# Thirteen narrow unread products before the rank sums become six wide ones on alternate column halves

**Trace summary.** One profiled execution on the slowest core, in us unless ns is written; L12 is line 12 of the kernel. 1 busy time (PEld: TensorE's weight loads), 2 busy tenths in 40 slices (PEclk: granted clock), 3 DMA queues, 4 the chain that ended last, 5 costly groups with the idle time before them and its releaser, 6 DMA issues.

```text
span 1450.0 us, 20301 instructions
## 1 busy us (share of the span) xinstructions
PE 1415.3 (98%) x6451; PEld 1086.9 (75%) x6451; DVE 1215.9 (84%) x1001; ACT 971.7 (67%) x703; POOL 510.8 (35%) x318
## 2 busy tenths in 40 slices
PE   6999989999999999999999999999999999999996
PEld 3466554778888888888888888888888888888873
DVE  5633367699999999999999999999999999999985
ACT  2245750277777777777777777777777777777762
POOL 4401124143333444444444333433443433444001
PEclk9999999999999999999999999999999999999998
DMA  7221136489999999999999999999999999999943
GB/s 256 86 62 56 43 127 243 189 337 366 375 380 379 381 389 384 383 380 378 387 380 387 375 384 387 384 380 383 387 376 374 379 371 380 382 381 376 358 137 129
DMA packets 85741, 459.32 MB, mean 317 GB/s; under 512 B 11852, under 2 KB 26450, under 8 KB 36562
## 3 DMA queue, kind: packets, MB, share of 16 engines
q1 hardware_dynamic: 75198, 431.92, 75.7%
q0 software_dynamic: 9072, 24.39, 7.2%
q10 hardware_dynamic: 1444, 2.66, 0.7%
HBM read 443.92 MB, written 23.66 MB: 322 GB/s over the span
## 4 chain that ended last, share of the span: by engine, by line
PE 78%; DVE 1%; DVEq 0%; issue 0%; ACT 0%; ACTq 0%
PE banks L1814 72%; PE banks L1783 2%; PE banks L1789 2%; PE banks L1850 1%; PE banks L1918 1%; PE banks L1796 0%; PE banks L1923 0%; DVE raw L1748 0%; PE banks L1777 0%; DVE glu_lin L1614 0%; DVE raw L1744 0%; DVEq L1618 0%; ACT hi L1395 0%; DVE glu_lin L1620 0%; ACT raw L1479 0%
## 5 line engine op out<-in xcount | busy, mean ns | idle before, releaser
L1579 DVE TENSOR_TENSOR lo<-raw,hi 128x2048 fp32r<-128x2048 f32 x383 | 863.5, 2288 | 68.5 <-ACT hi L1395 66.7
L1395 ACT ACTIVATE hi<-raw 128x2048 fp32r<-128x2048 f32 x382 | 729.6, 1919 | 243.3 <-PE banks L1814 243.3
L1814 PE MATMUL banks<-hi,x_hi 128*128 128x512 f32 x1040 | 285.2, 395 | 2.8 <-DVE glu_lin L1614 1.5
L1814 PE MATMUL banks<-lo,x_hi 128*128 128x512 f32 x1040 | 278.9, 389 | 0.0
L1814 PE MATMUL banks<-hi,x_lo 128*128 128x512 f32 x1040 | 278.9, 389 | 0.0
L1499 POOL TENSOR_SCALAR sel<-cst,rank_e 128x128 bf16<-128x128 f32 x120 | 216.7, 1817 | 127.8 <-issue 127.8
L1814 PEld LDWEIGHTS banks<-lo,x_hi 128*128 128x128 f32 x1040 | 195.2, 188 | 41.3
L1814 PEld LDWEIGHTS banks<-hi,x_lo 128*128 128x128 f32 x1040 | 195.2, 188 | 41.2
L1814 PEld LDWEIGHTS banks<-hi,x_hi 128*128 128x128 f32 x1040 | 190.4, 188 | 39.8 <-issue 3.5
L1519 POOL DMA_INDIRECT acc_dram<-ye,dst_row x31 | 50.0, 1612 | 363.8 <-ACT ye L1416 363.8
L1814 PE MATMUL banks<-hi,a_hi 128*128 128x512 f32 x496 | 156.2, 396 | 0.0
(11 more groups left out here) (279 smaller groups left out, 1193.8 us busy)
## 6 DMA issues: line engine op xcount, KB each, us to landing
raw<-in_w_exp_in SPq DMA_DIRECT2D x256, 1024.0 KB, 7.6
raw<-in_w_exp_out SPq DMA_DIRECT2D x128, 1024.0 KB, 7.0
raw<-in_w_in SPq DMA_DIRECT2D x9, 1024.0 KB, 7.9
raw<-in_w_out SPq DMA_DIRECT2D x4, 1024.0 KB, 5.0
x<-in_x SPq DMA_DIRECT2D x4, 512.0 KB, 6.3
h_dram<-x SPq DMA_DIRECT2D x4, 512.0 KB, 3.8
bias_in<-bias_dram SPq DMA_DIRECT2D x128, 3.0 KB
raw<-acc_dram SPq DMA_DIRECT2D x4, 512.0 KB, 5.9
```

The lines of the kernel that those rows point to most:

```text
L1395: act.activation(hi[:, c0 % PARTS, :], raw[:, ring_slot(c0), :], ACT.Copy).then_inc(hi_done, 1)
L1579: dve.tensor_tensor(lo[:, c0 % PARTS, :], raw[:, ring_slot(c0), :], w_hi.bitcast(F32), ALU.subtract).then_inc(lo_done, 1)
L1814: last = pe.matmul(psum[:, bank + n, :], s[:, k, :], w[:, at:at + 512], start=(first and m == 0 and new), stop=(closes and m == steps - 1 ...
```

**Timings so far.**

- Median of 3 runs: 1451.02 us (1450.99 to 1451.56)
- Span of the profiled execution: 1450.0 us
- TensorE (PE) busy: 1415.3 us, 98%
- VectorE (DVE) busy: 1215.9 us, 84%
- ScalarE (ACT) busy: 971.7 us, 67%
- GpSimd (POOL) busy: 510.8 us, 35%
- L1814, the experts' products, share of the chain that ended last: 72%

**Reference program.**

```python
def moe_ffn(h, w_router, b_router, w_exp_in, b_exp_in, w_exp_out, b_exp_out):
    ...
    logits = (x2 @ w_router + b_router).astype(jnp.float32)
    top_val, top_idx = lax.top_k(logits, TOP_K)
    gates = jax.nn.softmax(top_val, axis=-1)
    flat_e = top_idx.reshape(-1)
    order = jnp.argsort(flat_e)
    ...
    y = lax.map(expert_block, (row_tok.reshape(n_blocks, MOE_BLOCK), block_e)).reshape(n_rows, d)
    y = y * row_gate[:, None].astype(y.dtype)
    out = jax.ops.segment_sum(y, row_tok, num_segments=t)
```

**Change tried.** The thirteen fp32 products of a 128x128 identity with 128 columns of ones, all into bank 0, are replaced by six fp32 products with 512 moving columns and 64 stationary columns. They go in turn to partitions 0 to 63 of bank 0 and to partitions 64 to 127 of bank 1, three to each. Their results are not read either; the rank sums write bank 1 anew.

```diff
+                def keep_halves():
+
+                    for _ in range(3):
+                        for h in range(2):
+                            pe.matmul(psum[64 * h:64 * h + 64, h, :], ident[:, 0:64], cst[:, 0:512], start=True, stop=True)
+
...
                 keep_busy(4)
                 route(3)
-                keep_busy(13)
+                keep_halves()
 
                 pe.wait_ge(hot_ready, 1)
```

**Forecast.** The bound was a TensorE-VectorE chain before a full expert loop. Fillers of 3.17 us give way to six overlapping products of 3.0 us, ending about when hot_b is there: likeliest sum 0 to 0.2 us, 1451.2 us, range 1450.6 to 1453.6.

**Effect.** The kernel needs nearly the same time, 0.39% more.

| | before | after |
|---|---|---|
| Median of 3 runs | 1451.02 us | 1457.44 us (1456.58 to 1457.94) |
| Ratio to before, 95% interval | | 1.0039 (1.0026 to 1.0053) |
| Span of the profiled execution | 1450.0 us | 1456.2 us |
| Instructions of all engines | 20301 | 20273 |

The account below looks back on a forecast made before the run.

Parts of the forecast that it names:

- The fillers' length: Before the expert loop: six wide products overlap by column halves, 3.0 us instead of 5.2, ending at 281.7 us.
- The rank sums wait for VectorE: Before the expert loop: hot_b starts at 281.56 us, takes 0.29, and releases the rank sums at 281.91.
- Whatever moves the rank sums moves the end by as much: From rank sums to kernel end: sel0, x products and a full TensorE loop follow; likeliest shift 0 to 0.2 us.
- The other side that the prediction named: First expert's x products: half-used columns lower the clock, 4.73 us double, plus 2.0 us serial fillers: 1457.7 us; slower 0.17.

**Why the prediction was wrong.**

- **The fillers' length: right.** The forecast was that products on alternate column halves overlap and take about 3.0 us, where one after the other they would take 5.2. They took 2.80 us and ended 0.43 us before the rank sums' input was ready, so in the profiled execution the change cost nothing where it was made. The argument for it was weaker than the outcome: it set four bf16 bias products, 0.39 us together, beside one instruction of an fp32 product. A nearer measure is the expert loop's own instructions of the same 512 columns, 48 in 11.12 us or 0.23 each; four of those would be 0.93 us one after the other, so the reading that parts of the array overlap stands.
- **The rank sums wait for VectorE: right for the changed kernel.** They start 0.26 us later than before, and the products ahead of the change are as much later. It did not hold in the run with 28 instructions of tiny products added: its clock was at the lower level there, the half-width products took 4.49 us, and the rank sums waited for them and the tiny ones.
- **"Whatever moves the rank sums moves the end by as much": this step failed.** It took the path behind the rank sums as fixed but for a shift. The shift was 0.26 us and arrived at the end of the expert loop as 0.26 us; the other 6 us came in behind the loop. The sum had no term for the instructions that the change takes out of TensorE's stream.
- **The main cause.** The change takes 28 instructions out of TensorE's program ahead of a branch that skips unused code after the expert loop. The code that the branch jumps to had then not been fetched: its 16 KB packet started 3.15 us after the branch, where before it had started 1.6 us ahead of it. The branch took 5.5 us instead of 0.8, TensorE stood still for 2.6 us, the granted clock fell from 1.00 to the lower level, and the bias and residual products that followed lost another 3.4 us. With six narrow products in place of the thirteen, so the same 28 instructions fewer and no half-width product, the kernel took 1457.29 us. With the half-width products and 28 instructions of tiny products added it took 1451.21 us, and with the half-width products and without the branch 1451.11 us. Why the packet comes as late as 3.15 us after the branch is open.
- **The other side that the prediction named came near in time, 1457.7 us, by chance.** It had the clock fall during the x products, the first expert's products right after the change, because half the columns are used, with 2.0 us of fillers one after the other on top. No row of the kernel before shows that half-used columns lower the clock. In the changed kernel it was 1.00 there and the x products took 4.73 us as before; the fillers were not serial either. The clock did fall, some 1140 us later, after a stall that six narrow products in place of the thirteen gave as well.

**What to carry to other kernels.**

An edit that only changes the number of an engine's instructions can move a branch far behind it against the blocks in which code is fetched. Here the sign was a piece of the chain called "issue", with no releaser, right after a branch; look at that branch's own duration and at the instruction queue in the DMA view before blaming the edited work. A copy padded to the old number of instructions tells the two apart: here it gave 1451.21 us, where the edit had given 1457.44. Leaving the jump out, in a copy that can't serve an expert with more frames than one pass holds, gave 1451.11 us.

**What the runs showed of the hardware that was not expected.**

- A taken branch on TensorE took 0.47, 0.81, 5.5 and 5.9 us in four kernels, by when its code arrived: each ended 1.5 to 1.7 us after the 16 KB packet had.
- An idle of 2.6 us cost TensorE more afterwards than the idle itself: 3.4 us at the lower clock. In the two kernels with such an idle (2.62 and 2.85 us) the clock fell behind it; in the three without, it stayed at 1.00 there.
- In the profiled executions of three kernels the clock also fell for a short stretch ahead of the loop: at 202.55 us in the changed kernel, 76 us ahead of the change, at 278.09 us with six narrow products and at 277.89 us in the padded kernel. In all three the last expert products start within 0.5 us of the 1410.16 us of the kernel before.
- Two column halves of the array ran fp32 products of 512 columns nearly at twice the rate: twelve instructions in 2.80 us, where the output projection takes 0.435 us for each of that width, 5.2 us for twelve. The Trainium skill, page "TensorEngine Tiling (Array Packing)", section "Performance Considerations", gives two-fold column tiling for at most 64 stationary columns. The trace agrees: 5.2 / 2.80 = 1.9.
